# Layer 1's v and k from x times the scale alone, the reciprocal roots multiplied in behind their products

### Which function is being tuned?

```python
def rms_norm(x, w):
    xf = x.astype(jnp.float32)
    y = xf * lax.rsqrt(jnp.mean(xf * xf, axis=-1, keepdims=True) + EPS)
    return (y * w.astype(jnp.float32)).astype(x.dtype)
...
    for l in range(DEPTH):
...
        hx = rms_norm(x, norm_w[l]) * (1.0 + scale_x) + shift_x
        hc = rms_norm(ctx, norm_w[l]) * (1.0 + scale_c) + shift_c
        px = project(hx, w_in[l])
        pc = project(hc, w_in[l])
...
        k_x = rope_2d(px[5].reshape(B_, S_, N_KV_HEADS, HEAD_DIM), cos, sin)
        v_x = px[6].reshape(B_, S_, N_KV_HEADS, HEAD_DIM)
        attn_x = latent_attention(q_x, k_x, v_x, k_c, v_c, attn_sink[l])
        out_x = mixer_output(px, attn_x, conv_w[l], w_a_out[l], w_b_out[l], w_o[l])
...
        x = x + gate_x * out_x
    return rms_norm(x, final_norm_w)
```

### What was edited?

In layer 1 the tokens for v and k are x times the scale only: ScalarE writes the high half straight from x, VectorE the low half from x and the high one. The two steps no longer read the statistics. One column with the shift is put beside each token group (column 0 and column 641), so its product gives the shift's share; the group's matmuls are 386 and 258 columns wide instead of 384 and 256. Behind each product VectorE multiplies by the reciprocal root of each token and copies the shift's column to a small tile, and ScalarE adds it as a bias. In the plan, four of the eight latent tiles now stand ahead of the third-last output tile's context part, the others between the last ones; the roots are first inverted for the own tokens and their two neighbours (130 columns), the other latent ones later. The products of v's latent part follow on the second q, k's on the third; the fillers that stood between are left for later places. Layer 0's x comes as one tensor with one transfer per chunk, and its squares are made in one instruction of 896 columns. A few tiles in on-chip memory change places.

```diff
@@ -197,6 +198,9 @@
         else:
             spans = [(LAT, "h", 1, 0), (CTX, "h", MAIN, LAT)]
         t.parts = [Part(*span) for span in spans]
+        if lead:
+
+            t.parts[0].lead, t.parts[0].n, t.parts[1].lead, t.parts[1].n = 1, MAIN, 2, CTX + 2
         return [("slot", t, n) for n in range(len(spans))]
 
     def step(self, layer, pair, block):
...
@@ -300,18 +304,14 @@
                 v, k = self.tile("v", 1, 0), self.tile("k", 1, 0)
                 keys = k[0][1]
                 qs = [queries(pair) for pair in range(3)]
-                it += [("added", 0, 0), wo[KT - 3][1], ("stat", 1, 0)]
                 while due:
                     it.append(("modsum", due.pop(0)))
-                it += [("modv", 1, 0, 3 * KT), ("rstd", 1, 0), ("own",), wo[KT - 2][1]]
+                it += [("modv", 1, 0, 3 * KT), ("added", 0, 0), ("shift",), ("norm", 1, 0, 0, 4), wo[KT - 3][1]]
+                it += [("stat", 1, 0), ("rstd", 1, 0), ("own",), wo[KT - 2][1], ("norm", 1, 0, 4, 6), wo[KT - 1][1]]
                 qs.append(queries(3))
-                it += [wo[KT - 1][1], ("added", 0, 1), ("norm", 1, 0, 0, 1)] + qs[0][0] + [("norm", 1, 0, 1, 2)]
-                it += [("stat", 1, 1), ("table",)] + qs[1][0] + [("norm", 1, 0, 2, 4)] + qs[2][0]
-                it += [("norm", 1, 0, 4, 6)] + qs[3][0] + [("norm", 1, 0, 6, 8), ("rstd", 1, 1)]
-                for n in range(0, KT, 2):
-                    fill(1)
-                    it.append(("norm", 1, 1, n, n + 2))
-                it += [v[0], k[0]]
+                it += [("norm", 1, 0, 6, 8), ("added", 0, 1)] + qs[0][0] + [("norm", 1, 1, 0, 2)] + qs[1][0]
+                it += [("stat", 1, 1), ("table",), ("rest",), ("norm", 1, 1, 2, 5), v[0], ("rstd", 1, 1)]
+                it += [("norm", 1, 1, 5, 8)] + qs[2][0] + [k[0]] + qs[3][0] + [("rope", keys, 0)]
                 fill(1)
                 it += [v[1], ("stack", keys, 0), k[1], ("vturn", 1)]
                 fill(1)
...
@@ -442,7 +447,9 @@
             else:
                 after = self.split[t.ws_before()].ends
                 if t.layer:
-                    after, low = (self.items.index(("norm", 1, 0) + blocks) for blocks in KV_SPLIT[t.kind])
+                    wo = self.find("wo", 0, KT - (2 if t.kind == "v" else 1))
+                    after = self.items.index(("slot", wo, 1))
+                    low = self.items.index(("norm", 1) + ((0, 6, 8) if t.kind == "v" else (1, 0, 2)))
                 else:
                     low = next(n for n in range(after + 1, len(self.items)) if self.items[n][0] == "slot")
             self.low_after.setdefault(low, []).append(t)
...
@@ -633,7 +642,14 @@
         def src(part):
             if part.bank >= BANKS:
                 return pS[:, (part.bank - BANKS) * BANK:(part.bank - BANKS) * BANK + part.w]
-            return pp[:, part.bank, part.off:part.off + part.w]
+            return pp[:, part.bank, part.off + part.lead:part.off + part.lead + part.w]
+
+        def wait_kv(eng, part):
+
+            if part.kv is None:
+                wait_read(eng, part)
+            else:
+                eng.wait_ge(kv_ready, part.kv + 1)
 
         def mix(part):
             return slice(part.pos, part.pos + part.w)
...
@@ -771,6 +785,13 @@
             if part.rope is None:
                 places = places[:1]
             return [tensor[:, at:at + part.w] for tensor, at in places]
+
+        def kv_place(t, part):
+
+            if t.kind == "k":
+                return rope_places(t, part)[0]
+            (_, at, w), = key_cols(t, part)
+            return vraw[:, at:at + w]
 
         def roped(t, part):
 
...
@@ -817,8 +838,7 @@
             sp.dma_start(vec[:], vec_in).then_inc(vec_got, 16)
             for n in range(XCHUNKS):
                 k = slice(n * XK, (n + 1) * XK)
-                sp.dma_start(xs[:, k], xs_in[:, k]).then_inc(x_got[n], 16)
-                sp.dma_start(xo[:, k], xo_in[:, k]).then_inc(x_got[n], 16)
+                sp.dma_start(xa[:, k], xa_in[:, k]).then_inc(x_got[n], 16)
             for t in plan.tiles:
                 load(t)
                 if t.raw == plan.tables_after:
...
@@ -905,11 +926,10 @@
                     k = item[1]
                     if k == KT - 1:
                         continue
-                    act.wait_ge(x_got[k // XK], 32)
+                    act.wait_ge(x_got[k // XK], 16)
                     to = squares(k)
                     wait(act, sq_used, k - 2)
-                    act.activation(to[:, 0:STORE], xs[:, k, :], ACT.Square).then_inc(sq_ready, 1)
-                    act.activation(to[:, STORE:KEYS], xo[:, k, :], ACT.Square).then_inc(sq_ready, 1)
+                    act.activation(to, xa[:, k, :], ACT.Square).then_inc(sq_ready, 1)
                 elif kind == "stat":
 
                     layer, n = item[1:]
...
@@ -963,25 +983,33 @@
 
                     layer, part, k0, k1 = item[1:]
                     act.wait_ge(moda_ready, 1)
-                    if layer:
-
-                        wait_summed(act, plan.find("wo", 0, KT - 1).parts[part])
-                    if (layer, part, k0) == (1, 1, 0):
-
+                    wait_summed(act, plan.find("wo", 0, KT - 1).parts[part])
+                    if (part, k0) == (1, 0):
+
+                        wait_read(act, plan.find("wo", 0, KT - 1).parts[0])
                         act.activation(x_own[:], x1[:, :, OWN:OWN + BLK], ACT.Copy).then_inc(x_kept, 1)
                     _, col, w, _ = norm_parts(layer)[part]
                     s = 1 if col == MAIN else 0
                     for k in range(k0, k1):
-                        n = norm_before(layer, part, k)
-                        h = hf1[:, n % 4, 0:w]
-                        shift = modv[:, layer, k, s:s + 1]
-                        act.wait_ge(xn_ready, n + 1)
-                        act.activation(hS[:, 0, k, col:col + w], h, ACT.Identity, bias=shift)\
-                            .then_inc(hh_ready, 1)
+                        wait_read(act, plan.find("wo", 0, k).parts[part])
+                        act.activation(hS[:, 0, k, col:col + w], x1[:, k, col:col + w], ACT.Copy,
+                                       scale=mod_a[:, 1, k, s:s + 1]).then_inc(hh_ready, 1)
+                elif kind == "shift":
+                    act.wait_ge(modv_ready, list(plan.mods_before).index(("modv", 1, 0, 3 * KT)) + 1)
+                    wait_summed(act, plan.find("wo", 0, KT - 1).parts[0])
+                    for s, col in enumerate((0, MAIN - 1)):
+                        last = act.activation(hS[:, 0, :, col], modv[:, 1, 0:KT, s], ACT.Copy)
+                    last.then_inc(shift_hi, 1)
                 elif kind == "slot":
                     t, n = item[1:]
                     part, layer = t.parts[n], t.layer
-                    if t.kind == "v":
+                    if part.kv is not None:
+                        act.wait_ge(kv_scaled, part.kv + 1)
+                        wait_read(act, part)
+                        to = kv_place(t, part)
+                        act.activation(to, to, ACT.Identity, bias=kv_bias[:, part.kv:part.kv + 1])\
+                            .then_inc(kv_ready, 1)
+                    elif t.kind == "v":
                         wait_summed(act, part)
                         for a, b, w in key_cols(t, part):
                             last = act.activation(vraw[:, b:b + w], src(part)[:, a:a + w], ACT.Copy)
...
@@ -1299,7 +1326,7 @@
                         dve.tensor_scalar(g, g, 0.25, None, ALU.mult).then_inc(modg_ready, 1)
                 elif kind == "rstd":
                     layer, n = item[1:]
-                    a, w = stat_parts(1)[n]
+                    a, w = stat_parts(1)[n] if n else (OWN - 1, BLK + 2)
                     reciprocal(layer, n, acc[:, a:a + w] if layer else grouped())
                 elif kind == "own":
 
...
@@ -1314,20 +1341,42 @@
 
                     layer, part, k0, k1 = item[1:]
                     dve.wait_ge(moda_ready, 1)
-                    dve.wait_ge(rstd_ready, stat_before(layer) + part + 1)
+                    _, col, w, _ = norm_parts(layer)[part]
+                    s = 1 if col == MAIN else 0
                     for k in range(k0, k1):
-                        n = norm_before(layer, part, k)
-                        if part * KT + k >= 4:
-                            dve.wait_ge(hl_ready, n - 3)
-                        scaled(layer, part, k, hf1[:, n % 4])
-                        if k > k0:
-                            lowered(layer, part, k - 1, hf1[:, (n - 1) % 4])
-                    lowered(layer, part, k1 - 1, hf1[:, n % 4])
+                        wait_read(dve, plan.find("wo", 0, k).parts[part])
+                        dve.wait_ge(hh_ready, norm_before(layer, part, k) + 1)
+                        dve.scalar_tensor_tensor(out=hS[:, 1, k, col:col + w], in0=x1[:, k, col:col + w],
+                                                 scalar=mod_a[:, 1, k, s:s + 1],
```

(83 more changed lines are left out.)

26 lines of the change are left out of this document (12 added, 14 removed).

### Where does the old version spend its time?

One profiled execution on the slowest core, in us unless ns is written; L12 is line 12 of the kernel. 1 busy time (PEld: TensorE's weight loads), 2 busy tenths in 40 slices (PEclk: granted clock), 3 DMA queues, 4 the chain that ended last, 5 costly groups with the idle time before them and its releaser, 6 DMA issues.

```text
span 701.3 us, 15283 instructions; the slowest of 8 cores (698.8 to 701.3 us)
## 1 busy us (share of the span) xinstructions
PE 662.8 (95%) x5344; PEld 638.7 (91%) x5344; DVE 382.6 (55%) x856; ACT 262.4 (37%) x583; POOL 1.7 (0%) x11
## 2 busy tenths in 40 slices
PE   3799999999999999999999999999999969999996
PEld 1588999999999999999999999999999969999995
DVE  0355877657557667565554532335443687655323
ACT  4444753434342534344243322124321535333212
POOL 0000000000000000000000000000000000000000
PEclk9979999999999999999999999999999999999999
DMA  8964220412312212302323594433153207966661
GB/s 230 341 189 176 80 103 31 146 37 70 121 52 100 83 61 72 111 31 91 131 87 116 178 329 185 150 122 120 53 185 126 91 11 231 285 225 212 202 220 31
DMA packets 26617, 94.91 MB, mean 135 GB/s; under 512 B 2864, under 2 KB 4528, under 8 KB 26416
## 3 DMA queue, kind: packets, MB, share of 16 engines
q1 hardware_dynamic: 26400, 91.32, 39.0%
q10 hardware_dynamic: 144, 2.63, 1.2%
HBM read 93.41 MB, written 0.52 MB: 134 GB/s over the span
## 4 chain that ended last, share of the span: by engine, by line
PE 80%; DVE 8%; issue 4%; ACT 3%; DMA 2%; SPq 1%; DVEq 1%; ACTq 0%
PE pp L1532 18%; PE pp L1534 17%; PE pp L1533 17%; PE pp L1542 10%; PE pS L1680 3%; PE pM L1571 2%; PE pS L1666 2%; DMA xo<-xo_in 2%; PE pS L1667 2%; PE pp L1691 2%; PE pp L1692 2%; DVE hf L1164 1%; PE pS L1571 1%; PE pp L1621 1%; PE pp L1626 1%
## 5 line engine op out<-in xcount | busy, mean ns | idle before, releaser
L1532 PE MATMUL pp<-hS,ws 128*128 128x256 f32 (+2 forms) x768 | 240.9, 314 | 5.3 <-DVE hS L1185 3.0
L1534 PE MATMUL pp<-hS,ws 128*128 128x256 f32 (+2 forms) x768 | 238.0, 310 | 0.0
L1533 PE MATMUL pp<-hS,ws 128*128 128x256 f32 (+2 forms) x768 | 237.5, 309 | 0.0
L1532 PEld LDWEIGHTS pp<-hS,ws 128*128 128x128 f32 x768 | 144.9, 189 | 9.3 <-issue 9.3
L1533 PEld LDWEIGHTS pp<-hS,ws 128*128 128x128 f32 x768 | 145.5, 189 | 0.0
L1534 PEld LDWEIGHTS pp<-hS,ws 128*128 128x128 f32 x768 | 145.3, 189 | 0.0
L1152 DVE TENSOR_TENSOR ws<-raw,ws 128x1024 fp32r<-128x1024 f32 x48 | 58.6, 1220 | 11.7 <-ACT ws L854 11.5
L854 ACT ACTIVATE ws<-raw 128x1024 fp32r<-128x1024 f32 x48 | 50.6, 1054 | 27.4 <-PE pp L1534 27.2
L1023 ACT ACTIVATE tg<-pp 128x384 f32<-128x384 f32 (+2 forms) x48 | 18.4, 384 | 99.2 <-PE pp L1534 73.0
L1450 DVE TENSOR_TENSOR pt<-pS,pt 128x512 fp32r<-128x512 f32 (+1 forms) x56 | 31.4, 608 | 21.2 <-ACT pt L1077 21.2
L1532 PE MATMUL pp<-yS,ws 128*128 128x256 f32 (+1 forms) x128 | 40.2, 314 | 0.0
(11 more groups left out here) (206 smaller groups left out, 1021.4 us busy)
## 6 DMA issues: line engine op xcount, KB each, us to landing
raw<-wt SPq DMA_DIRECT2D x99, 512.0 KB, 4.6
mid<-wt SPq DMA_DIRECT2D x34, 512.0 KB, 6.6
more<-wt SPq DMA_DIRECT2D x29, 512.0 KB, 4.6
xs<-xs_in SPq DMA_DIRECT2D x4, 642.0 KB, 9.1
x<-xs_in ACTq DMA_DIRECT2D x1, 2568.0 KB, 16.9
early<-wt SPq DMA_DIRECT2D x2, 512.0 KB, 18.5
xo<-xo_in SPq DMA_DIRECT2D x4, 254.0 KB, 10.7
out<-h_own SPq DMA_DIRECT2D x2, 256.0 KB, 2.5
```

Source lines behind the costliest of these rows:

```text
L1532: pe.matmul(o, hi, a[:, 0, k, c], start=first, stop=False)
L1533: pe.matmul(o, hi, a[:, 1, k, c], start=False, stop=False)
L1534: last = pe.matmul(o, lo, a[:, 0, k, c], start=False, stop=end)
```

### How fast was the old version?

| what | before |
|---|---|
| measured time, median of 3 | 721.5 us (701.9 to 740.44) |
| the profiled execution's own time | 702.95 us |
| its span (slowest core) | 701.3 us |
| TensorE, matmul busy | 662.8 us (95%) |
| VectorE busy | 382.6 us (55%) |
| ScalarE busy | 262.4 us (37%) |
| HBM read | 93.41 MB, 134 GB/s |
| chain that ended last | 80% TensorE, 8% VectorE, 4% issue, 3% ScalarE, 2% DMA |

### Did it help?

Slower: a run takes 2.6% more time than it did.

The changed kernel takes 2.56% more: the ratio to the kernel before is 1.0256, with a 95% interval from 1.0233 to 1.028. The median is 720.36 us, against 711.87 us of the kernel before (701.9, 702.24, 721.5 and 740.44 us). The profiled execution took 719.86 us, against 702.95 us.

A forecast was written before the change was run, and what follows sets the result against it. TensorE was taken to bound the kernel, busy 95% of the span. From 703 us, 7 us given back made 696 us, the start 0 to 0.5 us either way; predicted 696.5 us, 8 in 10 between 691.5 and 702.5.

The forecast's parts named there:

- TensorE bounds the kernel: Whole kernel: TensorE busy 95% of the span, so only its idle or lower-clock time can be given back.
- I expect 2.5 us of idle time to stay there, with the full clock kept. That gives back 7 us.: Start of layer 1: of 9.5 us of idle time and low clock, 2.5 us idle stay and 7 us are gained.
- one cause: Start of layer 1: 7.8 us idle, because v's and k's token groups take three passes strictly behind the statistics.
- the prediction's own 9.5 us: Layer 1, 550 to 590 us: 7.8 us of TensorE idle time plus 1.7 us from a granted clock of 0.83.
- the start of the kernel is worth 0 to 0.5 us either way: Kernel start, 13.28 us wait for x: one transfer moves the same bytes, squares come whole; 0 to 0.5 us either way.
- The way to the other side: Layer 1: split passes queue first, q's products and scores come late, holes move, clock falls in more; 706 us.

### Why was the prediction wrong?

**The main cause.** The change moved TensorE's waits at the start of layer 1 into one hole of 5.94 us on all eight cores. In it the granted clock fell to half, came back to full for 3 to 5 us, and then stood at 0.81 until the end. With eight products without use put into the hole and nothing else altered (the filled kernel), the clock stayed at 1.00 and the kernel took 698.0 us in place of 720.7 us on the same chip at the same time. With a hole of 7.85 us held open in the kernel before, that one took 725.0 us in place of some 702.5 us. Both ways the 0.81 to the end comes with the hole, though not on every core: over all executions of the kernels compared there, 70 of 80 cores with a hole had a span of over 710 us, and 18 of 112 without one. The denser products behind it were not enough for it: from 600 to 680 us the filled kernel is busy 79.63 of 80 us at 1.00.

**The sum.** Counted on core 0 from layer 1's first q product to its first score product, and from there to the last matmul, the kernel before takes 48.93 + 95.93 = 144.9 us, the changed one 42.91 + 120.65 = 163.6 us, the filled one 39.00 + 102.47 = 141.5 us. Between the last two lie 22.1 us. A core of the changed kernel on another chip, whose clock was 1.00 up to the first score product except in the hole and right behind it, took 41.74 us to it, so 41.74 - 39.00 = 2.7 us are the half clock, and the other 19.4 us are the 0.81. Against the kernel before, the change is worth 144.9 - 141.5 = 3.4 us here, less 2.7, less 19.4, which makes the 18.7 us that were lost.

**That TensorE bounds the kernel, and that idle time and low clock at the start of layer 1 are what can be given back,** was right: TensorE was busy 30 of 30 us from 560 to 590 us after the change, and with the clock at 0.81 the way from the first score product to the last matmul took 120.65 us in place of 102.47 us in the filled kernel.

**"I expect 2.5 us of idle time to stay there, with the full clock kept. That gives back 7 us."** This step failed in both halves, and it carried the forecast. Idle time and low clock cost 9.5 us at the start of layer 1, and 2.5 of them were to stay. But 5.94 us of idle time stayed, and the clock was not kept, which by the sum above cost 2.7 + 19.4 = 22.1 us. The passes on v's and k's tokens were put ahead of the sums of squares in VectorE's and ScalarE's queues. VectorE waited 1.83 and 1.79 us for ScalarE, which each time did a 1.04 us pass over weights first, and the last sum of 0.42 us came at 557.19 us, with TensorE idle since 551.9. In the kernel before, the same sum had run at 550.22 us, and TensorE had waited 0.9 us for it. The prediction gave the idle time one cause, the passes on v's and k's tokens, and counted how much work VectorE would save (it did save 5.6 us of busy time). It named the sums as work in the same queue, but did not lay out what would stand in front of the one short instruction that TensorE waits for. It also took the clock of the stretch as something that recovers when the holes get fewer; in the kernel before, the holes were of 1 to 3 us with work between them, and the one whole hole was worse than the several.

**Even at full clock 7 us was too much.** The filled kernel still spends the hole's time, on products without use, and from layer 1's first q product on it gains 3.4 us over the kernel before: 9.9 us less up to the first score product, and 6.5 us more from there on, where four products of 1.95 us each, which filled part of the old holes, were moved. With 5.94 us of idle time in place of 2.5, the prediction's own 9.5 us give 3.6, near the 3.4 measured. Filling the hole with the kernel's own products did not give the rest: on another chip it made the changed kernel 3 us faster and not 6 to 9, because waits of 1.0 to 2.2 us for VectorE and ScalarE came back behind it.

**That the start of the kernel is worth 0 to 0.5 us either way** was mis-sized. The last piece of x landed at 17.7 us and not 18.8 us, by the median of the cores that waited for it, and layer 1's first q product began at 547.0 us and not 548.3 us, by the median of the eight cores: 1.3 us gained. The four transfers are issued by 4.7 us, the eight of before only by 6.7 us.

**The way to the other side** was named, at 706 us: holes that move instead of closing, and a clock that falls in them. Its kind was right. It expected q's products late, and they were not (548.20 us on core 0, before 548.01); and it had no price for 0.81, which was in no row of the kernel before.

By the Trainium skill, "TensorE: Matmul & The Clock Gate", section "Seeing it yourself", a peak-current limit takes a die to 13/16 of the clock once three of its cores run dense matmuls. The level agrees: 13/16 is 0.8125, and the rows show 0.81. Where it sets in, the runs here differ and decide: at the time when the kernel before takes 702 us, eight cores ran dense matmuls at 1.00 from 60 to 540 us, and in the traces 0.81 stood to the end only behind a hole; and in the kernel before with a hole, cores 4 and 5 stood at 1.00 to the end while 6 and 7 of their die had 0.81. The same section of the Trainium skill says that the limit depends on the data, and all-ones operands don't trip it. The products in the hole have ones as their weights, so what they show for the hole is shown with such products alone; the hole put into the kernel before doesn't rest on them.

**What stays open.** At two other times (one on another chip, one on the same) the kernel before took 712 us, with 0.81 in stretches in every kernel that was traced there, also where no hole is near; there the changed kernel stood at 0.9986 of the kernel before (on the other chip), and the kernel before with a hole at 1.0033 (on the same). So the hole brings 0.81 to the end at some times and not at others, and what differs between them no run shows. Nor are the kernels without the hole free of long executions at the time when the hole decides: the filled kernel took 714.2, 715.7 and 778.9 us beside 698.0 to 698.8 us, the kernel before 720.2, 720.9 and 752.1 us beside 702.1 to 702.7 us. In each of these some pairs of cores ran at a mean clock below 0.97, the others at 0.98 or more; as none was traced, what brought it down there stays open. The kernel with its own products in the hole was not run at that time either, so no run shows that a useful filling gives back the 22 us. Nor does any show whether the fall to half, the return of many cores at once, or both bring it: in the kernel before the clock fell to 0.50 for some 3 us on five of the cores without it.

### What carries over to other kernels?

Where all cores of a chip run one dense kernel, look at the longest single wait of TensorE, not at the sum of its waits: a hole of 6 us cost 22 us at one time, nearly nine in ten of them as a lower clock until the end, while 7.8 us of shorter waits before cost little more than themselves. At another time a hole of 7.85 us cost 2.7 us (714.45 against 711.74 us), so run the kernel before beside the changed one each time. When work is moved ahead on the helping engines, read their queues up to each short instruction that TensorE waits for (here a 0.42 us sum, which started 7 us later than before), and put that instruction first or give TensorE other products until it comes. Compare the granted clock of each stretch before explaining a difference by the instructions; 21 us more busy time of TensorE with nearly the same matmuls was the clock.

By the Trainium skill, "Perfetto Trace Analysis", section "Matmul Optimizations", the matmul engine scales power with utilization, so that matmuls should run back to back in batches. The runs agree: eight products without use made the kernel 22.7 us faster than leaving their place empty.

### What did the runs show of the hardware?

- A third level of the granted clock, 0.81, beside 0.50 and 1.00. At it, 80 us held 599 matmuls and not 705.
- It can stand from one hole until the end of the kernel, 145 us later, though TensorE had run at 1.00, busy 9.9 of 10 us in the mean, for 480 us before it.
- It also comes without a hole: at a time when the kernel before took 712 us, its cores 2 and 3 ran at 0.82 in the mean from 402 to 418 us, busy 16 of 16 us. Such stretches lasted up to some 16 us, and cores 0 and 1, 2 and 3, 4 and 5, 6 and 7 had theirs together.
- It is not one for the chip, nor for a die: in one execution two cores, 4 and 5, kept 1.00 and ended at 702.6 and 705.2 us, the six others at 720.2 to 723.2 us, 6 and 7 among them.
- The kernel before took 702 us and 712 us on the same chip at two times. At the time of the 712 us, the traces of three other kernels on that chip show stretches of 0.81; ratios of kernels that differ in their holes moved with it, from 1.0033 to 1.032 for the same pair.
- One transfer per chunk of x in place of two, with the same bytes, had the last piece in memory 1.1 us earlier, by the medians of the cores that waited for it.
